# A ninth place for expert weights in the first mixture-of-experts layer, and the last pass's masks made two thirds of the way later

## The chip, the cores and the metric

The kernel runs on one core of a Trainium2 chip. The metric is the device time of one execution in microseconds (us); the kernel before took 1316.1 us (median of three runs, 1314.53 to 1317.07). One further execution was recorded by the profiler; every duration below comes from it. The core has five engines that run their own instruction lists and wait for each other through semaphores: PE (TensorE, matrix products), DVE (VectorE), ACT (ScalarE), POOL (GpSimd) and SP (SyncE, which here only issues transfers). Transfers from all of them run on the same 16 DMA engines; q1 is the queue of SP, q10 that of ACT, q0 that of POOL.

## The reference, cut to what matters

A two-layer backbone on 256 latent and 256 context tokens of width 1024, all float32: layer 0 is a bidirectional state-space mixer, layer 1 differential attention; each is followed by a grouped top-2 mixture of 16 experts with hidden width 512. The change is in the mixture of layer 0, which sees all 512 tokens:

```python
wsel = wsel / jnp.sum(wsel, axis=-1, keepdims=True)
combine = jnp.sum(jax.nn.one_hot(idx, N_EXPERTS, dtype=F32) * wsel[..., None], axis=1).astype(h.dtype)
out = jnp.zeros_like(hf)
for e in range(N_EXPERTS):
    u = jax.nn.silu(hf @ w_gate[e]) * (hf @ w_up[e])
    out = out + combine[:, e:e + 1] * (u @ w_down[e])
```

Each expert has three matrices (gate, up, down) of 2 MB, so the layer reads 48 of them, about 100 MB.

## The kernel before

The first expert stage (object `moe0` of class `Moe`) lays the 1024 pairs of token and chosen expert out in ten **passes** of 128 rows, 0 to 9. Experts are ranked by how many tokens chose them; a pass holds one to three ranks, and `order` in the constructor says which. A pass n does, on PE: gate product (phase (n, 0)), up product (n, 1), transpose of the gated rows (`u_transpose`), down product (n, 2). The passes overlap: PE does gate(n+1), `u_transpose`(n), the transposes of the tokens of pass n+2 (`tokens_in`), up(n+1), down(n). In the last step the order is gate(9), `u_transpose`(8), down(8), up(9), `u_transpose`(9), down(9).

**Tokens.** Pass 0 makes its tokens by a product with a mask. For passes 1 to 9 POOL gathers rows from memory (`gathers`, L1713: 128 rows of 4 KB each), as soon as DVE has made the index list (mark IDX of `route_done`). The first two gathers go out one behind the other, each later one when the buffer before is free. PE executes `tokens_in(1)` between gate(0) and up(0).

**Weights.** Every 2 MB matrix goes into a *place*: six in `ring` (0 to 5), place 6 in `arena[:, 4096:8192]`, place 7 in `hT`. `Moe.__init__` works out at build time in which order the 48 matrices are used (`seq`), which place each takes, and behind whose last use (`after`); the places are given out in the order in which they come free. From the phase "down(8)" on (`keep`) places 6 and 7 take no matrix that is used later, since the stage's end gathers rows into them. SP issues the loads in this order (`sync_first` for the first eight, `sync_rest` for the others), waiting before each for the semaphore of the product that frees the place. `load` is L158. The ninth matrix, `seq[8]`, is the gate of rank 5, behind gate(0). Ranks from 3 on need the ranking (mark PERM), since the expert's number is read from a table.

**Masks of the last pass.** The rows of passes 0 to 8 are stored to memory (`rows_out`, L2000) and gathered back per token (`combine_pool`, L2239: eight gathers of 512 KB, into `cg`); those of pass 9 are added by products with a mask (`last_tensor`, L1961 and L1964). DVE makes this mask (`last_masks`, L1690 and L1691) in `arena[:, 1024:2048]` during pass 0, PE transposes it (`last_transpose`, L1948) behind down(1), ACT copies the result (L2017). Column range `arena[:, 2048:4096]` takes the gate rows `GM`, loaded by `gates_load` (L2249) behind the last weight load. `arena[:, 0:1152]` is scratch of the routing on DVE until the weights of the tokens are known (L1659 to L1676). Behind the stage, SP loads the attention's weights into the ring places as they come free (`att_sync`), and PE goes on with the attention's norm (L2418) and projections (L2566).

DVE's routing list ends, in this order, with the marks PERM, IDX and POS and the token weights (L1676, no mark of its own).

Of the kernel before, what the change touches and what calls it, by code (L numbers as in the profile page):

```python
# [18 lines left out]
ALU = mybir.AluOpType  # L19
# [6 lines left out]
TT = 4  # L26
# [3 lines left out]
SLOTS = 6  # L30
# [66 lines left out]
def backbone(nc, x, c, ctx, c_ctx, ada_w, ada_b, norm1_g, norm2_g,  # L97
# [4 lines left out]
    with es:  # L102
# [7 lines left out]
        ring = sb("ring", [P, SLOTS, SLOT])  # L110
# [25 lines left out]
        def slot(s, a):  # L136
            flat = ring[:, s, :] if s < SLOTS else (arena[:, 4096:8192], hT[:, :, :].rearrange("p k t -> p (k t)"))[s - SLOTS]
            return flat.rearrange("p (a b) -> p a b", a=a)
# [10 lines left out]
        SPLIT = SLOTS + 2  # L149
# [29 lines left out]

        def wait_full(pe, s, fill):  # L180

            n = 48 if s == SPLIT else 16
            pe.wait_ge(full[s], fill * n + n)
# [1076 lines left out]
        class Moe:  # L1260

            def __init__(self, tag, layer, tiles, order, ahead, slots, fills, before, norm_before, norm_bufs):
# [3 lines left out]
                nt = self.nt  # L1266
# [15 lines left out]
                done = (["M", "FIRST", "AB", "PERM", "IDX", "POS", "LAST"] if not self.masked else  # L1282
# [39 lines left out]
                keep = phases.index((G - 2, 2)) if nt == TT else len(phases)  # L1322
                self.place, self.after, self.holder = {}, {}, {}
                loads = list(fills)
                for i, u_ in enumerate(self.seq):
                    if i < len(slots):
                        s_ = slots[i]
                    else:
                        f = next(freed)
                        while self.place[f][0] >= SLOTS and closed[u_][0] > keep:  # L1330
                            f = next(freed)
# [311 lines left out]
            def place_rest(self, v, step):  # L1643
# [30 lines left out]
                else:  # L1674
                    step(tt(out=self.wl, in0=w2, in1=self.islast, op=ALU.mult))
                    step(tt(out=w2, in0=w2, in1=self.wl, op=ALU.subtract))  # L1676
# [51 lines left out]
            def sync_rest(self, sp):  # L1728
                expert = {r: r for r in range(NPRE)}
                for m, r in self.seq[len(self.slots):]:  # L1730
# [7 lines left out]
                    sp.wait_ge(*self.used(*self.after[(m, r)]))  # L1738
# [16 lines left out]
            def half_full(self, i, half):  # L1755
# [3 lines left out]
                return s_, f * (48 if s_ == SPLIT else 16) + 16 * pieces  # L1759
# [105 lines left out]
            def tensor(self, pe):  # L1865
# [7 lines left out]
                for n in range(G - 1):  # L1873
# [14 lines left out]
                    else:  # L1888
                        self.down(pe, n, j)
                        self.gate_or_up(pe, n + 1, 1 - j, 1)  # L1890
                    if n == 1 and not self.masked:
                        self.last_transpose(pe)
# [83 lines left out]
            def scalar(self, act):  # L1976
# [30 lines left out]
                for n in range(self.ng):  # L2007
# [7 lines left out]
                    if n == 1:  # L2015
# [9 lines left out]
            def vector(self, v, step):  # L2025
# [20 lines left out]
                else:  # L2046
                    self.last_masks(v, step)
                for n in range(self.ng):
# [19 lines left out]
                    else:  # L2068
                        v.wait_ge(self.row_stored[j], self.at["rows"][j] + 16 * (n // 2) + 16 * (self.nt // 2))
                        v.tensor_copy(Yb[:, j, NB:D], psum[:, 6, :]).then_inc(s["yb"], 1)  # L2070
                    if n == self.ng - 2:
                        gated_(n + 1)
# [237 lines left out]
            def crowded_vector(self, v, step):  # L2310

                if not self.masked:
# [11 lines left out]
                   (4, 5, 0, 2, 1, 3, 7, 6), (2, 2, 1, 1, 2, 2, 0, 0), None, None, (nA, nS, ngb, nh, njunk))  # L2324
# [51 lines left out]
        def mod_b_tensor(pe):  # L2376
            pe.wait_ge(A["small_in"], 144)
            pe.transpose(psum[:, 7, 0:40], mod_rows[0:40, :], ident[0:40, 0:40]).then_inc(cols_T, 1)
# [593 lines left out]
```

## Time and profile before

| | before |
|---|---|
| time, median of 3 runs | 1316.1 us |
| profiled execution: time / span | 1313.23 / 1311.6 us |
| PE busy | 1246.8 us (95% of the span) |
| DVE / ACT / POOL busy | 548.1 / 379.2 / 201.7 us |
| mean granted TensorE clock | 0.992 of full |
| read from memory | 336.36 MB |
| share of the last-ended chain on PE | 82% |

The page divides the span in 40 slices of 32.8 us. For each engine a digit gives the busy share in tenths; the stage in question is slices 18 to 25:

```profile
PE   5899999999999999999999997899999899999977
DMA  9233556666574583089999999970006237999997
GB/s 359 111 132 128 195 204 244 254 228 227 190 258 164 222 322 128 33 352 366 420 428 427 427 429 424 394 274 0 1 17 278 95 119 317 424 425 426 426 415 285
```

Both PE and the DMA engines are full in it. A line of the chain of waits is: start, duration, what. A line of an engine's timeline is: start, duration, engine, line, operation, written <- read, shapes, count, and in brackets the idle time before it with what ended it. The row of a stretch (`a:b`) gives its length, then busy time and instruction count of the five units, PEclk (granted clock as a share of full speed), the mean busy share of the DMA engines and the GB/s they moved.

### The profile page before, as it was taken

Reading aid. Unit: us, or ns where it says so; the run is one execution under the profiler, and the core shown is the slowest. Engines: PE = TensorE matmul, PEld = TensorE weight load, DVE = VectorE, ACT = ScalarE, POOL = GpSimd, SP = SyncE. Lnnn points to the kernel's source line nnn. Section 1 sums busy time; section 2 is a strip of 40 time slices with the busy share of each in tenths; the row PEclk is TensorE's granted clock in tenths of the full one; section 3 lists DMA queues with packets and bytes.
Section 4 is the critical chain, followed back from the end, with each engine's and each line's share of the span. In section 5 each row is a group of like instructions: output and inputs, shape, how many; then the busy total and the mean of one; then the engine's idle time right before and its main releaser. Section 6 shows DMA issues by size and latency. Waiting matters only on the chain.

```text
span 1311.6 us, 15029 instructions
## 1 busy us (share of the span) xinstructions
PE 1246.8 (95%) x5991; PEld 584.2 (45%) x5991; DVE 548.1 (42%) x902; ACT 379.2 (29%) x711; POOL 201.7 (15%) x192
## 2 busy tenths in 40 slices
PE   5899999999999999999999997899999899999977
PEld 3344444444445544574333432344444556444322
DVE  1448374655656412463111111662606755232213
ACT  2334667575757400201110100320115521000000
POOL 1001334343434310001000000311200300000000
PEclk9999999999999999999999999999999999999989
DMA  9233556666574583089999999970006237999997
GB/s 359 111 132 128 195 204 244 254 228 227 190 258 164 222 322 128 33 352 366 420 428 427 427 429 424 394 274 0 1 17 278 95 119 317 424 425 426 426 415 285
DMA packets 80495, 346.56 MB, mean 264 GB/s; under 512 B 9401, under 2 KB 27497, under 8 KB 65697
## 3 DMA queue, kind: packets, MB, share of 16 engines
q1 hardware_dynamic: 73643, 326.16, 63.4%
q10 hardware_dynamic: 4268, 10.44, 2.1%
q0 software_dynamic: 2512, 8.97, 1.7%
q8 instruction: 49, 0.80, 0.3%
q14 instruction: 23, 0.19, 0.0%
HBM read 336.36 MB, written 9.18 MB: 263 GB/s over the span
## 4 chain that ended last, share of the span: by engine, by line
PE 82%; DMA 6%; DVE 6%; ACT 2%; SPq 1%; issue 1%; ACTq 1%; POOL 0%; DVEq 0%; POOLq 0%
PE psum L1776 23%; PE psum L2566 10%; PE psum L802 10%; PE psum L813 8%; PE psum L1147 8%; DMA ring<-in_moe_w_down 5%; PE psum L327 3%; PE psum L1860 2%; PE psum L2618 2%; PE psum L846 2%; PE psum L866 1%; SPq L1748 1%; PE psum L1915 1%; PE psum L862 1%; DVE arena L1007 1%
## 5 line engine op out<-in xcount | busy, mean ns | idle before, releaser
L1776 PE MATMUL psum<-ring,arena 128*32 128x512 f32 (+2 forms) x1600 | 301.0, 599 | 13.2 <-DMA ring<-in_moe_w_down 8.0
L1776 PEld LDWEIGHTS psum<-ring,arena 128*32 128x32 f32 (+2 forms) x1600 | 90.1, 122 | 183.1 <-issue 163.0
L802 PE MATMUL psum<-hT,ring 128*128 128x512 f32 x384 | 169.7, 596 | 0.0
L2566 PE MATMUL psum<-ring,hT 128*128 128x512 f32 x320 | 138.9, 592 | 0.0
L1147 PE MATMUL psum<-ring 128*128 128x512 f32 x256 | 113.5, 601 | 1.3 <-ACT ring L961 1.3
L813 PE MATMUL psum<-hT,ring 128*128 128x512 f32 x256 | 112.5, 592 | 0.0
L802 PEld LDWEIGHTS psum<-hT,ring 128*128 128x128 f32 x384 | 71.3, 190 | 91.3 <-issue 91.3
L1007 DVE SCALAR_TENSOR_TENSOR arena<-arena,cols 128x512 f32<-128x512 f32 x96 | 92.0, 958 | 3.4
L2566 PEld LDWEIGHTS psum<-ring,hT 128*128 128x128 f32 x320 | 60.1, 190 | 73.0 <-issue 72.2
L1987 ACT ACTIVATE arena<-psum 128x512 f32<-128x512 f32 x17 | 18.1, 1067 | 215.7 <-PE psum L1776 215.7
L945 ACT ACTIVATE ring<-ring,dts 128x128 f32<-128x128 f32 x256 | 76.6, 389 | 0.5
L1147 PEld LDWEIGHTS psum<-ring 128*128 128x128 f32 x256 | 48.5, 192 | 60.4 <-issue 58.0
L1776 PE MATMUL psum<-arena 128*64 128x512 f32 (+2 forms) x192 | 74.2, 594 | 0.0
L1776 PE MATMUL psum<-hT,arena 128*64 128x512 f32 (+2 forms) x160 | 70.8, 595 | 0.8 <-DVE arena L2053 0.8
L813 PEld LDWEIGHTS psum<-hT,ring 128*128 128x128 f32 x256 | 47.4, 190 | 53.6 <-issue 53.6
L2036 DVE TENSOR_TENSOR arena<-arena,psum 128x512 f32<-128x512 f32 x17 | 18.2, 1068 | 109.7 <-PE psum L1776 109.7
L1037 DVE COPY X<-psum 128x256 f32<-128x256 f32 x16 | 6.8, 425 | 118.8 <-PE psum L846 118.8
L2646 ACT ACTIVATE arena<-psum 128x512 f32<-128x512 f32 x20 | 12.0, 598 | 116.6 <-PE psum L2566 116.6
L1093 POOL TENSOR_TENSOR arena<-arena,dts 128x512 f32<-128x512 f32 x32 | 38.9, 1236 | 39.0 <-ACT arena L927 35.8
L1084 POOL TENSOR_TENSOR ring<-ring,arena 128x512 f32<-128x512 f32 x16 | 20.4, 1275 | 149.5 <-ACT ring L938 149.5
L327 PE MATMUL psum<-arena,X 128*32 128x512 f32 x240 | 42.4, 605 | 0.0
L1997 ACT ACTIVATE arena<-psum 128x512 f32<-128x512 f32 x9 | 5.4, 598 | 120.5 <-PE psum L1776 120.5
(360 smaller groups left out, 1617.4 us busy)
## 6 DMA issues: line engine op xcount, KB each, us to landing
ring<-in_moe_w_gate SPq DMA_DIRECT2D x24, 2048.0 KB, 13.0
ring<-in_moe_w_up SPq DMA_DIRECT2D x23, 2048.0 KB, 17.6
ring<-in_moe_w_down SPq DMA_DIRECT2D x20, 2048.0 KB, 20.3
arena<-in_ada_w SPq DMA_DIRECT2D x60, 512.0 KB, 5.6
ring<-in_ssd_w_in SPq DMA_DIRECT2D x16, 1024.0 KB, 7.6
ring<-acs_d SPq DMA_DIRECT2D x16, 1024.0 KB, 6.9
ring<-in_da_w_in SPq DMA_DIRECT2D x6, 2048.0 KB, 18.5
ring<-in_ada_w SPq DMA_DIRECT2D x20, 512.0 KB, 4.9
```

The lines of the kernel that those rows point to most:

```text
L327: m = pe.matmul(psum[32 * j:32 * j + 32, 7, :], c_sil[:, k, :], ada_buf[p % 2][j // 2][:, (j % 2) * NB:(j % 2 + 1) * NB], start=False, sto ...
L802: mm = pe.matmul(psum[:, bank, :], w_[:, k, c0:c0 + P], hT[:, k, :], start=(k == 0), stop=(k == KD - 1))
L813: mm = pe.matmul(psum[:, 1, :], zw[b % 2][:, k, (i % 2) * P:(i % 2 + 1) * P], hT[:, k, :], start=(k == 0), stop=(k == KD - 1))
L846: mm = pe.matmul(dst, Bt[:, c_, g * STATE:(g + 1) * STATE], src, start=True, stop=True)
L945: m = act.activation(x_, x_, ACT.Relu, scale=-1.0, bias=ebias[:, b:b + 1])
L1007: ins = v.scalar_tensor_tensor(out=o, in0=u_[:, :, tap:tap + SEG], scalar=cols[:, t_:t_ + 1], in1=o, op0=ALU.mult, op1=ALU.add)
L1093: pool.tensor_tensor(out=XW[:, :, n, :].rearrange("p c (h e) -> p c h e", h=2), in0=xtok[:, i % 2].rearrange("p c (h e) -> p c h e", h=2), ...
L1147: mm = pe.matmul(psum[:, wout_bank(n), :], yT[:, k, t * P:(t + 1) * P], slot((4 + k // KD, k // KD)[half], KD)[:, k % KD, :], start=(k == ...
L1776: mm = pe.matmul(psum[rows, dst, :], lhsT[:, k, rows], weight(s_, a, k, part), start=(k == 0), stop=(k == a - 1))
L1860: m = pe.matmul(psum[:, k // 4, (k % 4) * P:(k % 4 + 1) * P], self.norm.rows[t][:, k * P:(k + 1) * P], (token_mask[j] if n else self.mask0 ...
L2566: mm = pe.matmul(psum[:, 4 + m_ % 2, :], hT[:, k, t * P:(t + 1) * P], slot(qkv_slot[n], KD)[:, k, :], start=(k == 0), stop=(k == KD - 1))
L2618: mm = pe.matmul(psum[:, 4 + 2 * n + t, :], oT[:, k, t * P:(t + 1) * P], slot(out_slot[n], KD)[:, k, :], start=(k == 0), stop=(k == KD - 1))
```

## The change

`slot` gets a ninth place `NINTH`, the columns 0 to 4095 of `arena` (16 KB of each partition). It shares the semaphore of the place `SPLIT`, which only the second expert stage uses; `filled` counts both.

- `seq[8]` goes into the new place. Its load waits for a new mark WEIGHTS, set by DVE's last routing instruction (L1676), which is the last that uses the scratch in these columns. All later loads take the place of the matrix freed one earlier. The ninth place takes no matrix used later than down(7) (`keep`).
- `last_masks` moves on DVE from pass 0 to behind the copy of pass 7's rows; `last_transpose` on PE from behind down(1) to between down(8) and up(9); ACT's copy from behind the rows of pass 1 to behind those of pass 8. `mod_b_tensor`, which writes the same bank, waits for this copy.
- `gates_load` on SP also waits for the last use of the ninth place and for the mark LAST.

```diff
         def slot(s, a):
-            flat = ring[:, s, :] if s < SLOTS else (arena[:, 4096:8192], hT[:, :, :].rearrange("p k t -> p (k t)"))[s - SLOTS]
+            flat = ring[:, s, :] if s < SLOTS else {SLOTS: arena[:, 4096:8192], SLOTS + 1: hT[:, :, :].rearrange("p k t -> p (k t)"), NINTH: arena[:, 0:4096]}[s]
...
-                keep = phases.index((G - 2, 2)) if nt == TT else len(phases)
+                keep = {} if self.masked else {SLOTS: phases.index((G - 2, 2)), SLOTS + 1: phases.index((G - 2, 2)), NINTH: phases.index((G - 3, 2))}
...
-                        while self.place[f][0] >= SLOTS and closed[u_][0] > keep:
+                        while closed[u_][0] > keep.get(self.place[f][0], len(phases)):
...
-                    step(tt(out=w2, in0=w2, in1=self.wl, op=ALU.subtract))
+                    tt(out=w2, in0=w2, in1=self.wl, op=ALU.subtract).then_inc(self.s["route_done"], 1)
...
-                for m, r in self.seq[len(self.slots):]:
+                for m, r in self.seq[len(self.slots) - (not self.masked):]:
...
-                    sp.wait_ge(*self.used(*self.after[(m, r)]))
+                    if (m, r) in self.after:
+                        sp.wait_ge(*self.used(*self.after[(m, r)]))
+                    else:
+                        sp.wait_ge(*self.routed("WEIGHTS"))
...
                         self.down(pe, n, j)
+                        self.last_transpose(pe)
                         self.gate_or_up(pe, n + 1, 1 - j, 1)
-                    if n == 1 and not self.masked:
-                        self.last_transpose(pe)
...
-                    if n == 1:
+                    if n == self.ng - 2:
                         act.wait_ge(s["rank_mm"], at["rank_mm"] + 3)
...
-                else:
-                    self.last_masks(v, step)
...
+                        if n == self.ng - 3:
+                            self.last_masks(v, step)
...
-                   (4, 5, 0, 2, 1, 3, 7, 6), (2, 2, 1, 1, 2, 2, 0, 0), None, None, (nA, nS, ngb, nh, njunk))
+                   (4, 5, 0, 2, 1, 3, 7, 6, NINTH), (2, 2, 1, 1, 2, 2, 0, 0, 0, 0), None, None, (nA, nS, ngb, nh, njunk))
...
             moe0.sync_rest(sp)
+            sp.wait_ge(*moe0.used(*moe0.holder[NINTH]))
+            sp.wait_ge(*moe0.routed("LAST"))
             moe0.gates_load(sp)
```

On SP, at the first loads behind the eighth (`moe_gate_mm` and `moe_up_mm` count finished gate and up products, `moe_route_done` the marks of DVE; a load of a looked-up expert shows as an ISA row and a DMA row). Before:

```order
L158 DMA arena<-in_moe_w_down 128x4096 [waits moe_h_T_mm,moe_rows_stored1,moe_rows_stored0]
L1734 TENSOR_LOAD arena [waits moe_route_done]
L1734 ISA x2
L158 ISA [waits moe_gate_mm]
L158 DMA ring<-in_moe_w_gate 128x4096
L158 DMA ring<-in_moe_w_up 128x4096 [waits moe_gate_mm]
L1734 TENSOR_LOAD arena
L1734 ISA x2
L158 ISA [waits moe_up_mm]
L158 DMA ring<-in_moe_w_gate 128x4096
L158 DMA ring<-in_moe_w_up 128x4096 [waits moe_up_mm]
L158 DMA ring<-in_moe_w_down 128x4096 [waits moe_gate_mm]
```

Now:

```order
L159 DMA arena<-in_moe_w_down 128x4096 [waits moe_h_T_mm,moe_rows_stored1,moe_rows_stored0]
L1738 TENSOR_LOAD arena [waits moe_route_done]
L1738 ISA x2
L159 ISA [waits moe_route_done]
L159 DMA arena<-in_moe_w_gate 128x4096
L159 DMA ring<-in_moe_w_up 128x4096 [waits moe_gate_mm]
L1738 TENSOR_LOAD arena
L1738 ISA x2
L159 ISA [waits moe_gate_mm]
L159 DMA ring<-in_moe_w_gate 128x4096
L159 DMA ring<-in_moe_w_up 128x4096 [waits moe_up_mm]
L159 DMA ring<-in_moe_w_down 128x4096 [waits moe_up_mm]
```

The ninth load (a gate matrix, the first ISA row behind the table reads) went to `ring` and waited for a gate product; now it goes to `arena` and waits for a mark of DVE. Each load behind it waits for the product that its forerunner waited for.

On PE, the transposes of the mask (L1948 before, L1954 now; they wait for the mark LAST in `moe_route_done`). Before, they stand behind down(1), and the stage's last step has none:

```order
L1948 MATMUL psum<-ident,arena 128x128 [waits moe_route_done]
L1948 MATMUL psum<-ident,arena 128x128 x3
L1776 MATMUL psum<-hT,arena 128x512 [waits slot7_full,moe_hgT_a,moe_silu]
...
L1776 MATMUL psum<-ring,arena 64x512 [waits slot1_full]
L1776 MATMUL psum<-ring,arena 64x512 x14
L2378 MATMUL psum<-ident,dts 128x40 [waits att_small_in]
L1785 MATMUL psum<-ident,arena 128x128 [waits moe_u_ready]
L1785 MATMUL psum<-ident,arena 128x128 x3
```

Now they stand between down(8) (matrices in slots 1 and 4) and up(9) (slots 2 and 5):

```order
L1783 MATMUL psum<-ring,arena 64x512 [waits slot4_full]
L1783 MATMUL psum<-ring,arena 64x512 x6
L1954 MATMUL psum<-ident,arena 128x128 [waits moe_route_done]
L1954 MATMUL psum<-ident,arena 128x128 x3
L1783 MATMUL psum<-ring,arena 64x512 [waits slot2_full]
L1783 MATMUL psum<-ring,arena 64x512 [waits slot5_full]
L1783 MATMUL psum<-ring,arena 64x512 x14
L2385 MATMUL psum<-ident,dts 128x40 [waits moe_last_ready,att_small_in]
L1792 MATMUL psum<-ident,arena 128x128 [waits moe_u_ready]
L1792 MATMUL psum<-ident,arena 128x128 x3
```

Four transposes moved from the second pass into the last step, and the 40-row transpose (L2378, now L2385) has got a wait for ACT's copy (`moe_last_ready`).

## Rows read from the trace of the kernel before

**Rows 1.** The chain of waits that ended last (start, us, what), through the stage.

```profile
594.46 6.38 DMA arena<-moe_h_d,arena
...
600.88 1.09 PE psum L1828 x8
...
653.83 0.59 PE psum L1948 x4
...
796.40 25.10 DMA ring<-in_moe_w_down
```

**Rows 2.** PE's timeline, last step of the stage and the combination behind it.

```profile
781.51 14.86 PE L1776 MATMUL psum<-ring,arena 128*64 128x512 f32 x64
...
797.74 1.07 PE L1776 MATMUL psum<-hT,arena 128*64 128x512 f32 x2 [0.79 <-DVE arena L2053]
800.27 0.64 PE L1776 MATMUL psum<-ring,arena 128*64 128x512 f32 x1 [1.46 <-DMA ring<-in_moe_w_down]
...
810.06 7.08 PE L1776 MATMUL psum<-ring,arena 128*64 128x512 f32 x30 [2.70 <-DMA ring<-in_moe_w_up]
...
821.54 7.08 PE L1776 MATMUL psum<-ring,arena 128*64 128x512 f32 x30 [0.78 <-DMA ring<-in_moe_w_down]
831.23 2.55 PE L1961 MATMUL psum<-hT,ident 128*128 128x512 f32 x4 [2.60 <-issue]
```

**Rows 3.** DMA and clock by stretches, between the eighth and ninth load.

```profile
590.00:591.00 1.00, 1.00 (x11) 1.00 (x11) 1.00 (x1) 0.00 (x0) 0.00 (x0) 1.00 0.00 0
...
598.00:599.00 1.00, 1.00 (x8) 0.37 (x6) 0.00 (x0) 0.00 (x0) 0.00 (x0) 1.00 0.69 287
...
602.00:603.00 1.00, 1.00 (x6) 0.39 (x8) 0.69 (x1) 0.17 (x1) 0.75 (x1) 1.00 0.46 147
```

**Rows 4.** SP's timeline: issues of the eighth, ninth and tenth load.

```profile
591.76 0.33 SPq L158 DMA_DIRECT2D arena<-in_moe_w_down  x1
600.58 0.36 SPq L158 DMA_DIRECT2D ring<-in_moe_w_gate  x1
```

**Rows 5.** DVE's timeline: end of the routing, and the mask of the last pass.

```profile
596.62 0.17 DVE L1676 TENSOR_TENSOR arena<-arena 128x8 f32<-128x8 f32 x1
...
610.05 3.02 DVE L1690 TENSOR_SCALAR arena<-arena 128x128 f32<-128x128 f32 x8
...
797.00 0.69 DVE L2053 COPY arena<-psum 128x512 f32<-128x512 f32 x1 [7.71 <-PE psum L1785]
```

**Rows 6.** DMA queues (packets, MB, share of 16 engines) in 599 to 601 us.

```profile
q0 software_dynamic: 219, 0.82, 100.9%
q1 hardware_dynamic: 4, 0.00, 0.1%
```

**Rows 7.** The same in 623 to 629 us, with a weight load and a gather under way.

```profile
q1 hardware_dynamic: 146, 2.13, 84.2%
q0 software_dynamic: 120, 0.43, 17.6%
```

**Rows 8.** The nine token gathers (line 1713), time from issue to landing.

```profile
DMA to landing us min/median/max: 6.2/10.9/11.0
```

**Rows 9.** Clock by stretches, in the second expert stage.

```profile
1252.00:1255.00 3.00, 0.03 (x4) 0.03 (x4) 0.00 (x0) 0.00 (x0) 0.00 (x0) 0.55 0.98 415
1255.00:1259.00 4.00, 4.00 (x20) 0.96 (x24) 0.00 (x0) 0.00 (x0) 0.00 (x0) 0.50 1.05 446
```

**Rows 10.** PE's timeline around the same place.

```profile
1254.97 7.39 PE L1776 MATMUL psum<-ring,arena 128*32 128x512 f32 x48 [3.84 <-DMA ring<-in_moe_w_down]
```

**Rows 11.** Clock by stretches, behind PE's wait of 2.60 us at 828.6 us.

```profile
833.00:834.00 1.00, 1.00 (x2) 0.39 (x2) 0.88 (x2) 0.00 (x0) 0.00 (x0) 0.50 1.03 397
```

**Rows 12.** ACT's last row store and POOL's first gather behind it, timelines.

```profile
808.17 0.34 ACTq L2000 DMA_DIRECT2D moe_y_d<-arena  x1
...
819.90 0.94 POOL L2239 DMA_INDIRECT hT<-moe_y_d,arena  x1 [88.81 <-DMA moe_y_d<-arena]
```

**Rows 13.** DVE's timeline: the first two gathered pairs are used.

```profile
829.01 0.75 DVE L2270 TENSOR_SCALAR hT<-hT,arena 128x1024 f32<-128x1024 f32 x1 [8.35 <-DMA hT<-moe_y_d,arena]
```

More of the change, by code:

```diff
@@ L148, in backbone @@
         full = [sem(f"slot{s}_full") for s in range(SLOTS + 3)]
-        SPLIT = SLOTS + 2
+        SPLIT, NINTH = SLOTS + 2, SLOTS + 3
+        full.append(full[SPLIT])
         def split_pieces():
@@ L178, in half_pieces, with filled @@
             return [(k0, k1, v.rearrange("p (k n) -> p k n", n=D)[:, :, part]) for v, k0, k1 in zip(split_pieces(), (0, 2, 3), (2, 3, 4))]
+        def filled(s, fill):
+            return 16 * moe0.end_fills[NINTH] + 48 * fill if s == SPLIT else 16 * fill
         def wait_full(pe, s, fill):
-            n = 48 if s == SPLIT else 16
-            pe.wait_ge(full[s], fill * n + n)
+            pe.wait_ge(full[s], filled(s, fill) + (48 if s == SPLIT else 16))
         def row(v):
@@ L1281, in __init__ @@
                 self.kept_last = 0 if self.masked else 16
-                done = (["M", "FIRST", "AB", "PERM", "IDX", "POS", "LAST"] if not self.masked else
+                done = (["M", "FIRST", "AB", "PERM", "IDX", "POS", "WEIGHTS", "LAST"] if not self.masked else
                         ["M", "FIRST", "MASK1", "PERM", "MASK2", "POS", "AB"] + [f"MASK{n}" for n in range(3, G)])
@@ L1758, in half_full @@
                 pieces = sum(len(half_pieces(self.place[u_][0], half)) for u_ in self.tail_units(i))
-                return s_, f * (48 if s_ == SPLIT else 16) + 16 * pieces
+                return s_, filled(s_, f) + 16 * pieces
             def product(self, pe, n, m, dst, lhsT, part=slice(0, NB)):
@@ L2377, in mod_b_tensor @@
             pe.wait_ge(A["small_in"], 144)
+            pe.wait_ge(moe0.s["last_ready"], moe0.at["last_ready"] + 1)
             pe.transpose(psum[:, 7, 0:40], mod_rows[0:40, :], ident[0:40, 0:40]).then_inc(cols_T, 1)
@@ L2799, in backbone @@
                    ((0, 0), (0, 1), (1, 0), (1, 1), (2, 0), (2, 1), (0, 2), (1, 2), (2, 2)),
-                   qkv_slot[2:6] + [7] + out_slot + [6, SPLIT], [f + 1 + (s_ in out_slot) for s_, f in enumerate(qkv_fill[0:SLOTS])] + qkv_fill[SLOTS:] + [0], moe0, norm_b,
+                   qkv_slot[2:6] + [7] + out_slot + [6, SPLIT], [f + 1 + (s_ in out_slot) for s_, f in enumerate(qkv_fill[0:SLOTS])] + qkv_fill[SLOTS:SLOTS + 2] + [0], moe0, norm_b,
                    (carve(arena, 10240, 1, D), carve(arena, 11264, 1, D), carve(arena, 12288, D),
```

## The prediction

> **What bounds the kernel now.** The page's slices come first: in slices 18 to 25 PE shows 9 and DMA 9 with 420 to 429 GB/s, so in this stage either of two resources can hold the time. The chain of waits tells which, and where [rows 1]. It enters the stage through the token gather of pass 1 (issued 594.46, landed 6.38 us later), whose transposes on PE start at 600.88, runs on PE alone until 796.4, and then goes over to a weight load. So from 601 to 796 us PE has no wait for data. The waits for weights stand in the last step, in PE's timeline [rows 2]: 1.46 us in down(8), 2.70 in up(9), 0.78 in down(9), and then 2.60 before the combination (L1961). The last one is put down to "issue", but DVE's timeline explains it: the first two gathered row blocks are there only at 829.01 [rows 13], DVE needs two instructions for them, and L1961 follows at 831.23. Those gathers start at 819.90, when the row store issued at 808.17 has landed [rows 12], and that store follows down(8). So two paths meet at the end: weights -> down(9), and down(8) -> row store -> gather -> sum. The second ends last.
>
> The ninth place is for the DMA engines. By stretches they stand still at 590 us, fall to 0.69 of their time at 598 and to 0.46 at 602 [rows 3]; SP issued the eighth load at 591.76 and the ninth only at 600.58, when gate(0) had given up a place [rows 4]. From 604 on they are full.
>
> **What the earlier load gives.** It waits for the mark behind L1676, which ends at 596.79 [rows 5]; SP issues some 0.2 us after its release (gate(0) ends at 600.4, the issue is at 600.58), so at 597.0 instead of 600.58. The hole at 590 us lies ahead of that and stays. What can be filled is 0.31 + 0.54 = 0.85 us in the two rows, and up to 1.4 us if I go by bytes (287 and 147 against 427 GB/s, which is 0.33 + 0.66, plus what the stretches beside them are short of). I take 1.0 us. From 604 on the DMA engines have no free time that a deeper queue could fill, so no weight can land earlier than by this 1.0 us, however many places there are. In the last step the depth is the old one anyway: the place is given up behind down(7), and the last matrix (down, rank 15) is still issued behind gate(9). If nothing else moved, all of the last step would be 1.0 us earlier.
>
> **What the earlier load costs.** It stands beside the gather that the chain goes through. In 599 to 601 us q0 alone holds the DMA engines with 0.82 MB, and q1 moves nothing [rows 6]: the two 512 KB gathers have them to themselves, because the eighth load is done and the ninth not out. With a load under way q0 gets 17.6% and q1 84.2% [rows 7], which is 0.43 MB in 6 us. Of the nine gathers the first two had the empty stretch and take about 6.2 to 6.4 us, and the median is 10.9, the longest 11.0 [rows 8]. With the ninth load issued at 597.0 and the eighth still moving, q1 is never empty when the first gather's data starts (598). I therefore give it the time of its seven successors: 594.46 + 10.9 = 605.4 instead of 600.84, 4.5 us later. Below it is bounded by 0 (the load gets going too late to meet it), above by 11.0 - 6.38 = 4.6. Nothing on PE can go in between: up(0) stands behind these transposes in PE's list, and gate(0) is over at 600.4. The Trainium skill, "DMA: Bandwidth & Descriptors", section "Queues, rings and completion order", says that each DMA engine goes round its queues packet by packet. By it a gather of 4 KB rows beside packets of 16 KB (2.13 MB in 146 packets is about that) would get one fifth, and 0.52 MB at a fifth of 427 GB/s would take 6.1 us, against 5 to 6 us extra that I read; the sum would be 0.4 us lower. The row of the gathers is nearer, and I stay with it.
>
> **The clock.** PE then stands for about 5.0 us (600.4 to 605.4). The nearest row is PE's wait of 3.84 us in the second expert stage [rows 10]: the granted clock fell to 0.5 (1.2 GHz) and was still there for the 4.0 us of matmuls that followed [rows 9], which cost 2.0 us. Behind 2.60 us of waiting at 828.6 it was at 0.50 too [rows 11], while the 2.70 us wait at 807.4 shows no drop. A wait of 5.0 us is longer than all of these. I take 1.8 us, bounds 0 and 2.0.
>
> **The moved mask.** The four transposes leave pass 1, where they stand on the chain with 0.59 us [rows 1]: -0.6. They return between down(8) and up(9), where before PE waited 2.70 us for up's matrix. DVE's eight masks and the addition (3.02 + 0.69 us, at 610 before) now follow pass 7's copy, in front of an idle time of 7.71 us [rows 5]; they fit with 4 us left, and if they didn't, u's copy at 797 would be late by the rest. ACT's copy (0.6 us) is done while up(9) runs, so the new wait of the 40-row transpose costs 0; without that cover it would cost at most the 0.6. On SP, the wait for LAST stands behind the last weight load, issued behind gate(9), later than the masks: 0. Behind it are queued the gate rows and the attention's weights; they wait their turn behind 20 us of loads in q1 in any case. The first of the attention's weights goes into a place freed by down(8) instead of gate(9), 11 us later, and still enters a full queue: 0.
>
> **The sum.** At PE's entry into the last step: 4.5 + 1.8 - 0.6 = 5.7 us late. In down(8) the weights are 1.0 us earlier and PE no longer waits. Without a wait its 32 matmuls from 797.74 take about 7.1 us (64 take 14.86 in the row at 781.51), which ends at 804.8, where before they ended at 800.27 + 7.09 = 807.4: the wait hid 2.5 us. So down(8) is 5.7 - 2.5 = 3.2 us late. up(9) and down(9) hide the rest in their waits of 2.70 and 0.78 and are no longer the last path. The row store runs partly behind the end of the weight loads, which now comes 1.0 us earlier while the store comes 3.2 us later: I take 0.4 us off (bounds 0 and 1.0). The gathers, DVE's sum and all that follows are PE's and DVE's work and move as a whole. Sum: 3.2 - 0.4 = +2.8 us. The profiled execution took 1313.23 us, so 1316.0 for it; it lies 2.9 us below the median of the runs, so I give 1318.9 us, 0.21% above 1316.1. With the bounds of this case (gather late by 3.5 to 4.6, clock 1.0 to 2.0, store 0 to 1.0) it is +0.4 to +3.7 us: 1316.5 to 1319.8.
>
> **The rivals.**
> - *The gather keeps its time.* The queues share differently at that moment, or the load's first packets come after 600 us. For: q1 needs time from issue to data, and q0 was moving by 598.5. Against: rows 7 and 8; the third gather, which met a queue only just refilled, belongs to the slow seven. Then PE comes 0.6 us earlier, all waits for weights shrink by 1.0 and the end moves by -1.0: 1315.1 us. It decides if the gather lands before about 602.
> - *The gather is late, the clock holds.* For: 2.70 us without a drop. Against: 3.84 us with one. 5.7 - 1.8 = 3.9 late, 1.4 at down(8), 1.0 at the end: 1317.1 us.
> - *The last step loses all its waits for weights*, because the queue's depth and not its rate set the landings: 1.46 + 2.70 + 0.78 = 4.9 us less, 1311.2. For: these waits are on the chain. Against: 427 GB/s without a hole from 604 on, and the depth there does not change.
> - *The load doesn't come earlier.* If SP's release is as late as gate(0), the order alone changes; the 0.6 us of the transposes goes into the wait at 800.27: 1316.1 us. Against: SP reaches the wait at 593, and L1676 ends at 596.8.
>
> **How the numbers follow.** Forecast 0.60, gather on time 0.16, clock holds 0.12, waits gone 0.05, nothing earlier 0.07. About 0.2% (2.6 us) is what a measurement of this kernel can tell from no change. The forecast lies just over this bound, and I give 0.36 of its 0.60 to slower by over 0.2% and 0.24 to within. With 0.02 of the clock case: slower 0.38. Within: 0.24 + 0.10 + 0.07 and 0.10 of the case with the gather on time = 0.51; faster: 0.05 and 0.06 of that case = 0.11. The three rivals between 1315.1 and 1317.1 belong in the range, the one at 1311.2 doesn't, and the medians scatter by about 1 us: 1313.8 to 1320.6.
>
> **What would show it.** Right: the ninth load's issue near 597.0, the first gather's landing near 605.4, PE idle 5 us at L1828 (before 0.5), PEclk 0.5 for some 3 to 4 us behind it; then PE without waits for weights in down(8) and up(9), down(8) ending near 810.6, the first y gather on POOL near 822.7, L1961 near 834. Wrong: a landing before 602, PEclk 1.00 at 606, or DMA shares under 0.9 after 604, which would mean that depth counts. The mask's step is wrong if DVE's copy for down(8) waits behind L1691, or the 40-row transpose for ACT.

## The result

The changed kernel is faster: 1312.16 us, median of 15 runs (1309.09 to 1316.12), against 1316.83 us, median of 15 runs (1312.35 to 1321.11), for the kernel before. The ratio is 0.9966, 95% interval 0.9956 to 0.9977, so 4.5 us or 0.34% (3.0 to 5.8 us). The forecast was slower by 0.21%, 1318.9 us, with a range that began at 1313.8 us. The profiled execution took 1311.15 us, with a span of 1309.5.

The chain of waits of the changed kernel through the stage (start, us, what); the rows before are [rows 1]:

```profile
595.21 6.43 DMA arena<-moe_h_d,arena
...
601.68 1.10 PE psum L1835 x8
602.77 14.02 PE psum L1783 x96
...
773.64 25.50 DMA ring<-in_moe_w_down
...
807.09 10.07 DMA moe_y_d<-arena
...
818.65 8.54 DMA hT<-moe_y_d,arena
```

The gather of pass 1, on which the forecast rested, lands 6.43 us after its issue, as before (6.38), and PE's full passes follow it. The chain then names the last step's weight load, the row store behind down(8) and the gather of the stored rows (issued at 817.41). SP's timeline shows that the ninth load did come earlier, 0.36 us behind the mark's instruction (L1680 ends at 597.54), and not behind gate(0) as in [rows 4]:

```profile
592.51 0.33 SPq L159 DMA_DIRECT2D arena<-in_moe_w_down  x1
597.73 0.36 SPq L159 DMA_DIRECT2D arena<-in_moe_w_gate  x1
601.16 0.34 SPq L159 DMA_DIRECT2D ring<-in_moe_w_up  x1
```

The DMA engines have no hole left at 602 us (before: 147 GB/s, [rows 3]), and PE's clock is at full speed at 606, where the forecast had it at half:

```profile
602.00:603.00 1.00, 1.00 (x10) 0.73 (x9) 0.19 (x1) 0.82 (x2) 0.00 (x0) 1.00 1.18 504
606.00:607.00 1.00, 1.00 (x6) 0.29 (x4) 0.00 (x0) 0.00 (x0) 0.00 (x0) 1.00 1.00 422
```

PE's timeline of the last step, against [rows 2]: the waits for weights are 0.93 (before 1.46), 1.10 (2.70) and 0.73 us (0.78). The step from 2.70 to 1.10 is no sign of earlier weights: the mask's transposes and the first two matmuls of up(9) now stand in front of this wait, and the kernel with the moved mask alone shows 1.11 and 1.13 us.

```profile
799.19 7.08 PE L1783 MATMUL psum<-ring,arena 128*64 128x512 f32 x30 [0.93 <-DMA ring<-in_moe_w_down]
808.96 7.08 PE L1783 MATMUL psum<-ring,arena 128*64 128x512 f32 x30 [1.10 <-DMA ring<-in_moe_w_up]
...
820.39 7.08 PE L1783 MATMUL psum<-ring,arena 128*64 128x512 f32 x30 [0.73 <-DMA ring<-in_moe_w_down]
829.44 3.30 PE L1967 MATMUL psum<-hT,ident 128*128 128x512 f32 x4 [1.96 <-DVE hT L2277]
```

The absolute times of two executions can't be compared directly: the first gather, where it isn't held, is issued between 593.8 and 600.4 us in the profiles of this study. So everything in the stage is counted from the issue of the first gather. From there, in the first two profiles, down(8)'s rows are stored at 213.7 us (808.17 - 594.46) before and 211.9 after, and the attention's first product (L2566, now L2573) starts at 253.3 and 250.8.

The bytes moved can be compared in the same way, by summing the GB/s of two-microsecond stretches, on the time scale of the first profile. At 600 us the changed kernel is 0.13 MB ahead, at 604 us 0.71 MB, and between 0.69 and 0.80 MB from there to 836. But a lead of this size also appears by chance: the second profile of the kernel before is 0.37 MB ahead of the first one at 600 us, where nothing was changed, and stays so. What the change does is the step between 600 and 604 us: 0.58, 0.61 and 0.58 MB in the three profiles of the changed kernel, and at most 0.06 MB, and backwards, in five profiles whose ninth load waits for gate(0) (the second one of the kernel before, and those of the moved mask and of the late ninth load below). At 427 GB/s this is 1.4 us, won in the hole, and it neither grows nor shrinks afterwards.

### The profile page after: what moved, and what is told of

It is laid out like the page before. It is cut to its first block, busy times and chain, and to the rows that moved or that the text cites. A ratio compares the mean times of both kernels' runs of the same rounds, so it can differ in the third digit from the quotient of the medians.

```text
span 1309.5 us, 15030 instructions
## 1 busy us (share of the span) xinstructions
PE 1247.0 (95%) x5991; PEld 582.9 (45%) x5991; DVE 548.5 (42%) x902; ACT 379.0 (29%) x711; POOL 200.9 (15%) x192
## 4 chain that ended last, share of the span: by engine, by line
PE 80%; DMA 8%; DVE 6%; ACT 2%; SPq 1%; issue 1%; ACTq 1%; POOL 0%; DVEq 0%; POOLq 0%
PE psum L1783 21%; PE psum L2573 11%; PE psum L806 10%; PE psum L817 8%; PE psum L1151 8%; DMA ring<-in_moe_w_down 5%; PE psum L331 3%; PE psum L1867 2%; PE psum L2625 2%; PE psum L850 2%; PE psum L870 2%; SPq L1755 1%; PE psum L1921 1%; PE psum L866 1%; DVE arena L1011 1%; PE psum L827 1%
## 5 line engine op out<-in xcount | busy, mean ns | idle before, releaser
L1783 PE MATMUL psum<-ring,arena 128*32 128x512 f32 (+2 forms) x1504 | 315.6, 598 | 12.1 <-DMA ring<-in_moe_w_down 7.4
L1783 PEld LDWEIGHTS psum<-ring,arena 128*32 128x32 f32 (+2 forms) x1504 | 95.3, 124 | 174.8 <-issue 156.3
L2573 PE MATMUL psum<-ring,hT 128*128 128x512 f32 x320 | 138.9, 592 | 0.0
L1783 PE MATMUL psum<-arena 128*32 128x512 f32 (+2 forms) x304 | 109.3, 594 | 0.0
L2573 PEld LDWEIGHTS psum<-ring,hT 128*128 128x128 f32 x320 | 60.1, 190 | 73.0 <-issue 72.2
L1993 ACT ACTIVATE arena<-psum 128x512 f32<-128x512 f32 x17 | 18.2, 1068 | 215.4 <-PE psum L1783 215.4
L1783 PE MATMUL psum<-hT,arena 128*64 128x512 f32 (+2 forms) x144 | 63.5, 594 | 0.0
L1783 PEld LDWEIGHTS psum<-arena 128*32 128x32 f32 (+2 forms) x304 | 31.3, 126 | 42.6 <-issue 42.4
L2653 ACT ACTIVATE arena<-psum 128x512 f32<-128x512 f32 x20 | 12.0, 598 | 116.6 <-PE psum L2573 116.6
```

Of the source, the lines that this page charges most:

```text
L1783: mm = pe.matmul(psum[rows, dst, :], lhsT[:, k, rows], weight(s_, a, k, part), start=(k == 0), stop=(k == a - 1))
L2573: mm = pe.matmul(psum[:, 4 + m_ % 2, :], hT[:, k, t * P:(t + 1) * P], slot(qkv_slot[n], KD)[:, k, :], start=(k == 0), stop=(k == KD - 1))
```

## The experiments

Each was timed beside the kernel before on one chip. All times in it are counted from the issue of the first gather, in one profile each. "Matrix" is when PE goes on with the second matrix of down(8), which it has waited for; "sum" is the first product of the combination (L1961, now L1967); "stage" is the attention's first product; a "drop" is a stretch in which PE's granted clock was 0.5 (1.2 GHz).

| kernel | ratio to before (95% interval) | gather until PE's use, us | matrix at, us | row store at, us | sum at, us | stage, us | drops between gather and row store |
|---|---|---|---|---|---|---|---|
| before, two profiles | 1 | 6.4, 6.4 | 205.8, 205.2 | 213.7, 213.1 | 236.8, 236.0 | 253.3, 252.4 | none |
| changed, three profiles | 0.9966, 0.9973, 0.9968 | 6.5, 6.6, 6.5 | 204.0, 203.9, 203.9 | 211.9, 211.8, 211.8 | 234.2, 234.4, 234.3 | 250.8, 249.8, 249.7 | none |
| moved mask only, three | 0.9987, 0.9986, 1.0003 | 6.4, 6.6, 6.5 | 205.4, 205.8, 205.4 | 213.3, 213.7, 215.0 | 236.3, 236.2, 238.8 | 252.8, 252.7, 255.9 | none, none, one (805 to 810 us) |
| ninth load late | 0.9985 (0.9966 to 1.0004) | 6.3 | 205.3 | 213.2 | 235.7 | 252.2 | none |
| gather held 1.5 us | 1.0038 (1.0022 to 1.0054) | 10.5 | no wait | 216.2 | 239.3 | 256.5 | double length, 605 to 613 |
| gather held behind the load | 1.0042 (1.0027 to 1.0057) | 12.0 | no wait | 217.8 | 240.6 | 255.5 | triple length, 608 to 619 |
| gather held, queues empty | one run only | 4.4 | 205.1 | 213.0 | 235.5 | 250.9 | none |
| early matrix of rank 0 | 0.9986 (0.9970 to 1.0003) | 7.9 | no wait | 213.0 | 235.9 | 251.2 | one, 602 to 607 |
| the same with busy matmuls | 0.9985 (0.9970 to 1.0000) | 9.1 | no wait | 212.4 | 235.1 | 252.9 | none |

These columns are differences of rows in the timelines of POOL, ACT and PE. Where the gather was held, its issue is later, and the lengths don't hold that (1.5 us for the short hold, some 3.2 us for the two others). In the last row PE's use of the gather also stands behind the busy matmuls, so 9.1 us is no measure of the gather.

### The changed kernel again, and the kernel before

The first and the last are the changed kernel without an edit, the middle one is the kernel before.

> The changed kernel once more, as the measure for the others. Theory A (transfer lead): the gain is the DMA time that was idle around 598 to 604 us and is now used; the profile of the changed kernel shows a lead of about 0.8 MB, 1.8 us, carried to the stage's end. By it alone the ratio to the kernel before is 0.9986 (1.8 us) and the larger first measurement (0.9966) came with something that the two profiles do not show. Theory B (lead and clock): the shorter waits of PE in the last step also make drops of its clock rarer, so the median gains more than one profile shows; then the ratio is again near 0.9966 and the mean clock of the runs is on average higher than before's.

> The changed kernel again beside the others on this chip. Ratio 0.997 within 0.1%; a lead of 0.8 MB in its profile as in the first one.

> The kernel before, unchanged, as its own null and for a second profile of it. Both theories: ratio 1.000 within 0.15%. Theory A (lead only): PE's waits for weights in the last step are again 1.5 and 2.7 us. Theory B (lead and clock): one of this kernel's profiles shows a drop of the granted clock inside the last step (797 to 829 us), which costs 1.7 us and which the first profile did not have.

Measured: 0.9973 (0.9959 to 0.9987) and 0.9968 (0.9952 to 0.9984); the kernel before gives 0.9995 (0.9977 to 1.0013) against itself. The gain is real and its size stable, 0.27 to 0.34%; 0.9973 lies between theory A's 0.9986 and theory B's 0.9966. The lead shows in these profiles too: the step of 0.6 MB between 600 and 604 us, and 0.70 to 0.88 MB in all at 604 against the first profile of the kernel before. Stage lengths in the traces give 2.7 us (252.8 against 250.1 on average); at the sum it is 2.1 us (236.4 against 234.3). The ratios give 3.6 to 4.5 us, with intervals of 1.4 to 2.1 us to each side. The two kernels' profiles show different drops of the clock at other places, too; in the kernel before, one ran from 815 to 819 us, in up(9), of the second profile:

```profile
816.00:817.00 1.00, 1.00 (x5) 0.28 (x4) 0.00 (x0) 0.00 (x0) 0.00 (x0) 0.50 0.96 406
```

That speaks for theory B, but the changed kernel had one at 820 to 824 as well. The mean clocks of all runs don't decide it: on one chip the changed kernel has 0.9916 (12 runs) and the kernel before 0.9916 (31), on the other 0.9926 (12) against 0.9908 (35). Whether drops become rarer isn't settled, and the 1 to 2 us between traces and ratios stay open.

### The moved mask alone

```diff
-                   (4, 5, 0, 2, 1, 3, 7, 6, NINTH), (2, 2, 1, 1, 2, 2, 0, 0, 0, 0), None, None, (nA, nS, ngb, nh, njunk))
+                   (4, 5, 0, 2, 1, 3, 7, 6), (2, 2, 1, 1, 2, 2, 0, 0, 0, 0), None, None, (nA, nS, ngb, nh, njunk))
...
-                for m, r in self.seq[len(self.slots) - (not self.masked):]:
+                for m, r in self.seq[len(self.slots):]:
...
-            sp.wait_ge(*moe0.used(*moe0.holder[NINTH]))
```

> Only the moved mask, its transposes and the waits that go with it; eight places as before. Theory A and B: the transposes' 0.59 us leave PE's full passes and PE then waits that much longer for the same weights, so 1316.8 us within 1 us, ratio 1.000. Rival: the moved transposes are a part of the gain (they leave the chain, and behind down(8) they fill a wait), then 0.6 to 2 us faster, ratio 0.9985 to 0.9995.

> Only the moved mask once more, to halve its interval. If the first 0.9987 was scatter, the ratio is 1.000 within 0.1%; if the moved transposes are a part of the gain, it is again 0.9982 to 0.9990.

> Only the moved mask a third time. In its two profiles the stage from the first gather to the attention's first product is 252.7 us, against 252.9 in two profiles of the kernel before, yet the times gave 0.9987 and 0.9986. If the traces tell all: 0.9995 to 1.0005; if something outside the stage comes with it, again under 0.9990.

Measured: 0.9987 (0.9971 to 1.0002), 0.9986 (0.9969 to 1.0003), 1.0003 (0.9985 to 1.0021). Every interval holds 1. The first two values lie where the rival had put them, the third doesn't. The traces give no gain: stages of 252.8 and 252.7 us against 253.3 and 252.4, the matrix of down(8) at 205.4 and 205.8 against 205.8 and 205.2. The third profile is 3 us longer, with a drop in the last step, where PE waits for weights (row of that stretch):

```profile
806.00:807.00 1.00, 1.00 (x4) 0.24 (x2) 0.00 (x0) 0.00 (x0) 0.00 (x0) 0.50 1.00 426
```

So the step "the transposes' 0.6 us go into the wait for weights" stands, as far as 0.1% can tell. The timeline shows where: from the token transposes of pass 3 to those of pass 4, PE needs 22.4 us instead of 22.8, and this 0.4 us is gone again when down(8)'s matrix lands.

### The ninth place without the earlier load

```diff
                         sp.wait_ge(*self.routed("WEIGHTS"))
+                        sp.wait_ge(*self.used(0, 1))
```

> The ninth place is there, but its load waits for gate(0) as the ninth load before did. The two loads behind it also come out then, and all later loads keep their deeper queue. Theory A: the hole at 602 us is as before, no lead, no gain beyond the moved mask: ratio 1.000 (at most 0.9995, as the third load is queued sooner). Rival (depth): what helps is that SP issues each load one place earlier in the whole stage; then the ratio stays at 0.9966 to 0.9975.

Measured: 0.9985 (0.9966 to 1.0004), between the 1.000 of theory A (at most 0.9995) and the rival's 0.9966 to 0.9975; the interval holds 1 and also the changed kernel's 0.9973, so the time alone decides nothing. The traces do. In its timelines the ninth load goes out at 601.01, behind gate(0) (the third load now follows at 602.79), and the bytes show no step between 600 and 604 us (-0.03 MB). PE waits 1.44 us in down(8), where the changed kernel waits 0.93; the row store is issued at 808.09:

```profile
800.19 7.08 PE L1784 MATMUL psum<-ring,arena 128*64 128x512 f32 x30 [1.44 <-DMA ring<-in_moe_w_down]
808.09 0.34 ACTq L2007 DMA_DIRECT2D moe_y_d<-arena  x1
```

From the first gather's issue (594.85) that is 205.3 and 213.2 us, as in the kernel before and with the moved mask alone; the three changed profiles have 203.9 to 204.0 and 211.8 to 211.9. The difference, 1.4 us, is the time of the 0.6 MB. It arrives in full at the sum (235.7 against 234.3). So the load in the hole pays 1.4 us, and the deeper queue, which is in full force here, pays nothing up to the row store. Behind it the depth has an effect that nobody expected: POOL's first gather of the stored rows follows the issue of the row store by 10.3 us here, by 10.3 to 10.6 in the changed kernel, and by 11.3 to 11.8 in the two kernels without a ninth place. At the sum 0.7 us of this are left (235.7 against 236.4), no more than the two profiles of the kernel before differ (0.8).

### The gather behind the load

The first gather on POOL waits for the mark WEIGHTS, as the ninth load does:

```diff
                     if n == 1:
-                        pool.wait_ge(*self.routed("IDX"))
+                        pool.wait_ge(*self.routed("WEIGHTS"))
```

> The changed kernel, with the first token gather held until the mark behind which the ninth load is issued as well, so that the load reaches the DMA queues first. My failed step said that a gather beside a load needs 10.9 us. Theory A: that holds if the load's packets are in the queue first, and the gather was fast only because it came first: issue to landing 9 to 11 us, PE waits 7 to 8 us before the tokens' transposes, its clock falls behind it, and the time is 4 to 7 us above the changed kernel's. Rival: the first gather is fast whatever stands beside it: landing 6.4 us after issue, PE waits 3.8 us, time 1 to 3 us above the changed kernel's.

Measured: 1322.21 us, ratio 1.0042 (1.0027 to 1.0057), that is some 10 us above the changed kernel, more than either theory said. The gather is issued at 601.51, 0.7 us behind the load, and needs 12.0 us; its first packets move at 606.0. PE's row for the tokens' transposes:

```profile
613.52 1.97 PE L1835 MATMUL psum<-ident,arena 128*128 128x128 f32 x8 [9.29 <-DMA arena<-moe_h_d,arena]
```

The eight transposes take 1.97 us instead of 1.09: the clock is down. Since the hold itself is some 3 us here, two more runs separate the parts.

### The gather held, the queues empty

The same hold, and the ninth load (with all behind it) waits as well:

```diff
                         sp.wait_ge(*self.routed("WEIGHTS"))
+                        sp.wait_ge(self.s["h_T_mm"], self.at["h_T_mm"] + 4)
```

> The first gather held as in the run before with the held gather (it waits for the mark WEIGHTS), but the ninth load and all behind it held too, until the tokens' transposes of pass 1 are done: the gather meets empty queues. Theory A (a gather behind a load is slow, held or not doesn't matter): 5.5 to 6.4 us from issue to landing, against 12.0 with the load in front. Rival (the hold itself makes it slow, for instance through POOL): 10 us or more.

Measured: from issue (600.07) to PE's use (604.50) 4.4 us, less than in any other run and below theory A's 5.5 to 6.4 us. In 601 to 605 us the queues show the gathers alone, as in [rows 6]:

```profile
q0 software_dynamic: 213, 0.81, 72.8%
q1 hardware_dynamic: 8, 0.02, 1.1%
```

The hold doesn't slow a gather. It also shows that 6.4 us in the kernel before is not the time of a free gather. Here the first packets of q0 move 1.7 us behind the issue, in 601 to 602 us:

```profile
q0 software_dynamic: 8, 0.03, 31.1%
```

In the kernel before they move 3.9 us behind it, at 598.4, and until then the eighth load has the DMA engines: 2 us of the 6.4 are the end of that load.

### The gather held by 1.5 us

```diff
                     if n == 1:
-                        pool.wait_ge(*self.routed("IDX"))
+                        pool.wait_ge(*self.routed("POS"))
```

> The changed kernel, with the first gather held by one mark only (POS for IDX, 1.5 us). It is still issued about 1 us ahead of the ninth load, but its data, which needs 4 us from the issue, comes up behind the load's. If what counts is whose packets reach the DMA engines first: landing 9 to 11 us after issue, PE waits 4.5 to 6 us, 1.5 to 4 us above the changed kernel. If what counts is the order of issue: landing 6.4 us, PE waits 2 us, 0 to 2 us above the changed kernel.

Measured: 1320.0 us, ratio 1.0038 (1.0022 to 1.0054). The landing and the wait are those of the first theory, or 0.1 us above; the cost is not: against the changed kernel it is some 9 us by the ratios, and 7.9 us in the traces with the 1.5 us of the hold counted in, where 1.5 to 4 were expected. The gather is issued at 596.89, 1.0 us *ahead* of the load at 597.90, and is slow all the same, 10.5 us. PE waits 6.09 us; the row of PE's timeline, and the clock while it stands still and while it works again:

```profile
607.41 1.97 PE L1835 MATMUL psum<-ident,arena 128*128 128x128 f32 x8 [6.09 <-DMA arena<-moe_h_d,arena]
```

```profile
606.00:607.00 1.00, 0.00 (x0) 0.00 (x0) 0.00 (x0) 0.00 (x0) 0.00 (x0) 0.50 1.10 463
...
611.00:612.00 1.00, 1.00 (x6) 0.32 (x4) 0.00 (x0) 0.00 (x0) 0.00 (x0) 0.50 0.84 356
```

The queues tell the two cases apart. Columns are packets, MB, share. First the changed kernel in 600 to 602 us (the load was issued at 597.73, the gather at 595.21), then this run in 602 to 608 us:

```profile
q0 software_dynamic: 145, 0.53, 64.8%
q1 hardware_dynamic: 23, 0.36, 42.1%
```

```profile
q1 hardware_dynamic: 143, 2.08, 82.3%
q0 software_dynamic: 130, 0.49, 20.2%
```

In the changed kernel q0 has no packet before 599 us; until then the eighth load fills the engines:

```profile
q1 hardware_dynamic: 26, 0.43, 100.2%
```

This row is for 598 to 599 us. Then the gather has the engines nearly alone, and the ninth load, issued at 597.73, moves its first 16 KB packets only from 600.8 on. Held by 1.5 us, the gather starts at 599.2 (changed kernel: 599.0), but with half the packets (35 in 599 to 600 us, against 68), the ninth load joins in at 599.8, and the gather is left with the fifth that [rows 7] show for its successors. The order of issue does not decide: here the gather was issued 1.0 us ahead and lost, where 2.5 us (595.21 against 597.73) had been enough. Nor does a transfer's issue tell when its data move: the gather's first packets came 1.7 us behind it with empty queues and 3.9 us behind it under the end of the eighth load, those of the eighth load within a microsecond (592.51, packets from 593).

Order alone does not explain all of it: in the run with the gather behind the load it still had a fifth at 610 us, beside a load that was issued at 604.27, 2.8 us after it. That looks like turns between two queues that both have packets waiting. No row shows the choice itself, so the mechanism stays open; shown is that 1.5 us of hold take the gather from 6.5 to 10.5 us.

### An earlier load in another hole

The ninth place takes the down matrix of rank 0, whose expert needs no ranking; the scratch of the routing moves out of its columns:

```diff
-                   ((0, 1), (0, 2), (1, 1), (1, 2), (0, 0), (1, 0), (2, 1), (2, 2)),
-                   (4, 5, 0, 2, 1, 3, 7, 6, NINTH), (2,
+                   ((0, 1), (0, 2), (1, 1), (1, 2), (0, 0), (1, 0), (2, 1), (2, 0), (2, 2)),
+                   (4, 5, 0, 2, 1, 3, 7, NINTH, 6), (2,
...
+                sc_at, pr_at = (0, 1024) if self.masked else (15360, 13312)
...
-            moe0.sync_first(sp, SLOTS, ([moe0.scored()], stored + [(moe0.s["h_T_mm"], 2)]))
+            moe0.sync_first(sp, SLOTS, ([moe0.scored()], [moe0.routed("M")], stored + [(moe0.s["h_T_mm"], 2)]))
```

and, in the second run, `keep_busy(pe, 4, 14)` between gate(0) and the tokens' transposes.

> The changed kernel with another matrix in the ninth place: the down matrix of rank 0, whose expert is known without the ranking, so that its load can be issued behind the mark M (581.3 us) and fills the hole of 4.4 us at 588 to 593; the routing's scratch lies in other columns. The hole at 602 us comes back. Theory A: what counts is the DMA time used before 604 us; the lead is 4.4 us instead of 1.85, PE no longer waits for weights in down(8), the row store goes out 3 us earlier than before the change and L1967 starts some 4.5 us earlier: 1316.4 - 4.5 = 1311.9 or, with the part that two profiles do not show, 1310; ratio 0.9950 to 0.9966. Rival: the gain came from the order or from the moved mask; then no better than the changed kernel, 0.9965 to 0.998.

> The kernel with the early down matrix of rank 0, and 14 matmuls into an unused bank (1.6 us) in front of the tokens' transposes, where PE waited 1.98 us and its clock fell behind it. Theory A: without the drop (1.7 us) PE enters the full passes 1.5 us late instead of 3.2, and the row store goes out at 211.3 us behind the first gather's issue instead of 213.0 (changed kernel 211.9): the stage is 1.5 us shorter than with the early matrix alone and 0 to 0.5 us shorter than the changed kernel's; ratio 0.9965 to 0.997. Rival: the drop is not tied to this wait; clock and stage as before, ratio 0.9986.

Measured: 0.9986 (0.9970 to 1.0003) and 0.9985 (0.9970 to 1.0000). The first lies outside both of its expectations (0.9950 to 0.9966, and 0.9965 to 0.998): half of the changed kernel's gain is gone. The load did fill the hole (first row; 0 GB/s there in [rows 3]), and the lead at 604 us was 2.2 MB. But the gather took 7.9 us, and PE's clock fell behind the wait of 1.98 us (second row):

```profile
590.00:592.00 2.00, 2.00 (x21) 2.00 (x20) 1.67 (x4) 0.90 (x2) 0.00 (x0) 1.00 1.01 434
604.00:605.00 1.00, 1.00 (x4) 0.24 (x2) 0.00 (x0) 0.00 (x0) 0.02 (x1) 0.50 1.11 475
612.00:640.00 28.00, 28.00 (x202) 9.51 (x196) 3.81 (x5) 2.19 (x3) 0.93 (x1) 1.00 1.00 388
```

The third row shows a hole that comes back: 388 GB/s in 612 to 640 us, where the kernel before moves 418; the lead falls to 1.4 MB. I put this down to places that come free later, which no run tests. In the last step PE no longer waits for weights in down(8) and up(9), so what is won on the DMA side is lost on PE at the stage's start. My second expectation missed its own size: 14 calls are 28 matmuls in the trace and take 3.39 us, not 1.6:

```profile
602.76 3.39 PE L291 MATMUL psum<-ones,ident 128*128 128x128 f32 x28
605.99 1.04 PE L1836 MATMUL psum<-ident,arena 128*128 128x128 f32 x8
```

The clock held (transposes 1.04 us), and the row store came 0.6 us earlier than without the matmuls (212.4 against 213.0), not at the 211.3 expected. The stage was 1.7 us longer; a drop of double length followed in the combination (831 to 839 us). The ratio is the one that the rival had said, though the clock at this wait did change.

## Why the prediction was wrong

**The step that failed** is the one called "What the earlier load costs", with its term of 4.5 us: "With the ninth load issued at 597.0 and the eighth still moving, q1 is never empty when the first gather's data starts (598). I therefore give it the time of its seven successors". The gather kept its time, 6.43 us. q1 wasn't empty, and yet the gather went first: its packets moved when the eighth load's were through, ahead of the ninth's. The premise (q1 is never empty) came true, the conclusion didn't: the seven successors are issued while loads are queued, this gather was issued 2.5 us ahead of the load that was to slow it, and the run with 1.0 us shows that this mattered. The Trainium skill, "DMA: Bandwidth & Descriptors", section "Queues, rings and completion order", says that each DMA engine takes turns between its queues packet by packet; the fifth of the rate was my estimate from that. With the gather held, 0.49 of 2.57 MB in 602 to 608 us agree with it. In the changed kernel the gather has 0.53 of 0.89 MB in 600 to 602 us, which does not, and the measurement decides.

**The clock's 1.8 us** went with it. The mechanism is there: both held gathers bring the drop, and PE then works at 0.5 for 4.8 and 4.9 us, which costs 2.4 us instead of 1.8. The kernel with the gather held by 1.5 us is close to the one that the forecast described: the forecast's 2.8 us and the hold's 1.5 give 4.3 us over the kernel before, and 0.38% are 5.0 us (2.9 to 7.1). Its second drop in the combination (834 to 841 us) was not in the forecast.

**The lead** was mis-sized: 1.0 us taken ("up to 1.4 us if I go by bytes"), 1.4 measured, by the step of 0.6 MB and by the run with the late ninth load. The busy share misleads at the seam: 601 to 602 us counts 1.42 of the time at 299 GB/s. The bytes are the better measure.

**A reading that was wrong:** "from 601 to 796 us PE has no wait for data". No wait is listed there, but some 0.7 us of one hide in a row that merges 64 matmuls: 14.86 us at 781.51 [rows 2], where without a wait 32 take 7.09, as in the kernel with the gather held by 1.5 us:

```profile
805.23 7.09 PE L1783 MATMUL psum<-ring,arena 128*64 128x512 f32 x32 [0.78 <-DVE arena L2057]
```

From the last token transposes to the start of down(8) PE needed 24.1 us before (773.63 to 797.74), 23.5 in the second profile, and 23.2 in all three profiles of the changed kernel. So a part of the lead was paid out ahead of the last step. In the sum, the upper bound is 3.5 us and not 3.7 (4.6 + 2.0 - 0.6 - 2.5).

**The moved mask** (0.6 us into a wait, DVE, ACT and SP at nothing) stands by the traces: masks at 789.61 to 793.35, uT's copy at 796.44 with 3.09 us idle, no wait at L2385. That the depth gives nothing to the weights stands by the run with the late ninth load.

**The rival that came in** is "the gather keeps its time", given 0.16 and -1.0 us. It was too small on both ends. The early load gives 1.4 us. And POOL's first gather of the stored rows follows the issue of the row store by 10.3 us instead of 11.7; I took 0.4 for this in the forecast, because of the lead, and nothing in the rival. It isn't the lead, since the kernel with the late ninth load has it too; the kernels with a ninth place have in common that SP issues the attention's first weights later (806.30 in the changed kernel, 798.51 before), which I had put at 0. That this is the cause is not shown. From the kernel before's first profile to the changed kernel's, POOL's first gather of stored rows is 3.2 us earlier; 2.5 us are left at the attention's first product, and 2.1 at the sum on average over the profiles. The rest up to the 3.6 to 4.5 us of the ratios is not explained. The measured time lies nearest to another rival, "the last step loses all its waits for weights" (1311.2 us), but that one did not happen: PE still waits 0.93, 1.10 and 0.73 us. Nor did I see that the profiled execution, 2.9 us below the median, was one without a drop in the last step, which cost a further 1.7 us in the second profile (30 matmuls of up(9) in 8.78 us instead of 7.08).

## What to carry to other kernels

When a transfer on the critical chain and a prefetch start within microseconds of each other, the order of issue is not enough: with 2.5 us of lead over a 2 MB load from SP a POOL gather kept its time here, with 1.0 us it took 10.5 us instead of 6.5, and the kernel was 0.7% slower. A prefetch pays by the bytes that it moves in a hole; sum the bytes of both traces from a common event, take the step across the hole and not the total, since two profiles of one kernel differed by 0.4 MB before it. To tell such a load from the deeper queue that comes with it, build the kernel with the place and without the early load. Before calling a difference of a few microseconds, look where PE's clock falls in several executions.

## What was not expected of the hardware

- A 512 KB gather: 4.4 us from issue to use with empty queues, 6.4 behind the end of a load, 10.5 to 12.0 under loads, with 20% of the bytes against 16 KB packets.
- A gather issued while a load is moving had no packet until that load's were nearly through: 3.9 us behind its issue in the kernel before, 1.7 us with empty queues.
- Most of the clock's drops lasted 3.4 us at 0.5, which is 1.7 us of PE's time; some were twice as long, and one three times. Over the fourteen profiles there were 3 to 7 of them in an execution, without the one at its very end, at places that differ from run to run. In the profile behind the short hold of the gather the clock fell while PE stood still and was at 0.5 for another 4.8 us of work.
